# An eight-core streaming-encoder block: first stage requeued, the second attention's prologue moved between the first attention's last steps, two barriers removed

## The chip, the cores and the metric

The kernel runs on the 8 cores of one Trainium2 chip, as one program per core with no communication between cores. The metric is the device time in microseconds (us) of the slowest core; lower is better. The engines are called PE (TensorE, matmul), ACT (ScalarE), DVE (VectorE), POOL (GpSimd) and SP (SyncE). SP and POOL issue the DMAs here.

## The reference

One layer for BATCH 4, SEQ 2048, D_MODEL 2048 (8 stick-breaking heads and 8 latent heads of width 128, D_FF 5632):

```python
h = rmsnorm(x, g_attn_pre)
q_sb, k_sb, v_sb, c_q, c_kv, k_rope = split(h @ w_in)      # 1024, 1024, 1024, 512, 256, 64 columns
o_sb = stick_breaking_attention(q_sb, k_sb, v_sb)          # z = q.k*scale, s < t only
       # A = exp(log_sigmoid(z) + sum of -softplus(z) over the keys between s and t); o = A @ v
q = rmsnorm(c_q, g_cq) @ w_uq;  kv = rmsnorm(c_kv, g_ckv) @ w_ukv
o_mla = softmax((q_nope.k_nope + rope(q_rope).rope(k_rope)) * scale, block-causal by 64) @ v
x = x + rmsnorm(concat(rmsnorm(o_sb), rmsnorm(o_mla)) @ w_o, g_attn_post)
u = causal_depthwise_conv(rmsnorm(x, g_ffn_pre) @ w_up)    # width 3
x = x + rmsnorm((gelu(u_gate) * u_val) @ w_down, g_ffn_post)
```

## The kernel before

Two cores share a batch element. Each core reads all 2048 positions of its element as context, and owns four chunks of 256 positions (258 columns with a halo of two) for which it computes queries and output. The order on every engine is the order in which the program is written: each engine has one in-order queue, and semaphores tie the queues together. The stages are:

- **A, input** (`a_sp`, `a_pool`, `a_pe`, `a_act`, `a_dve`). `x_p` comes in tiles `xa`. ACT squares each (`square`, into `sq`), PE sums over the features with a matrix of ones (`ones`), ACT forms the reciprocal root as exp(-0.5 ln) (`rsqrt`, into `rsb`), and DVE writes the normed, transposed `xT` (`norm`). For each turn n of 512 positions PE makes the 256 kv-latent rows (`ckv`) and the rotary key (`wkr`, then a float32 `pairsum` matmul), DVE makes the angle table (`table`) of which ACT takes the sine (`sine`), and ACT and DVE together select the core's own positions into `xO` (`lower`, then `select`). Between these PE makes keys K, values V and queries Q of the first head, in the order of the list `F0` (`first`). Then the q latent is made from `xO` with `wcq` for four chunks s.
- **B, stick-breaking attention** (`b_pe`, `b_act`, `b_dve`, `b_pool`), 8 heads of 20 steps, t = 0 to 159, each step with two blocks of 128 keys. In step t PE makes scores `z(t)`, ACT `EZ` = exp(z), ACT `SP` = ln(1+EZ), PE the running sum (`cumulate`, and one step later `complete`), ACT `EC` = exp of it, DVE `Am` = EZ*EC, PE `weigh` with V. ACT's order in a step is EZ(t), EC(t-1), SP(t). Projection units of the next head are spread between these over 40 half steps by `unit_sched`; after each unit DVE copies its PSUM bank (6 or 7, in turn) out. Heads 0 to 5 have K, Q and V units, head 6 has K and Q, head 7 one small sum ("SS").
- **C, latent attention** (`c_pe`, `c_act`, `c_dve`, `c_pool`). A prologue of NP = 28 units (16 `vm`, 4 each of `qn`, `qr`, `kn`) makes the values of four heads and queries and keys of head 0; then 160 steps of scores, exp and weighting.
- **D** and **E**, the output projection with the second norm, and the feed-forward part, which the change leaves alone but for one wait on `hflag`.

Between stages stands `barrier()`, at which all five engines wait for each other. SBUF is given out by an arena: a tile that takes the place of another may be loaded only when that one is no longer read. In B three lines set the pace of ACT:

```python
if t >= 2:
    act.wait_ge(s_am, t - 1)                                             # Am(t-2) done
act.activation(EZ[t % 2][:], psA[:, 0:2, 0:CH], AF.Exp).then_inc(s_ez, 1)
```

Of the kernel before, what the change touches and what calls it, by code (L numbers as in the profile page):

```python
# [90 lines left out]
def build_program():  # L91
# [6 lines left out]
    x_p = din("x_p", [16, 128, 16, 128])  # L98
# [69 lines left out]
    s_const, s_cset = sem("const_loaded"), sem("const_set")  # L168
# [59 lines left out]
    qT = [AR.alloc("qT0", [128, 4, CHP], BF16)]

    def a_sp():  # L230
        def load(p):
            if p >= 3:
                sp.wait_ge(s_nrm, p - 2)
            sp.dma_start(out=xa[p % 3][:], in_=x_p.ap()[p]).then_inc(s_xa[p % 3], 16)

        load(0)
        load(1)
        sp.dma_start(out=hf[:], in_=hf_d.ap()).then_inc(s_const, 16)
        sp.dma_start(out=sel[:], in_=sel_d.ap()).then_inc(s_const, 16)
        sp.dma_start(out=pairsum[:], in_=psum_d.ap()).then_inc(s_const, 16)  # L240
        for p in range(2, 16):
            load(p)
            if p in (4, 8, 12):
                sp.wait_ge(s_tab, 2 * (p // 4))
                sp.dma_start(out=tmpi[:], in_=bass.AP(pos_ctx, (p // 4) * 512, [[0, 128], [1, 512]])).then_inc(s_pos, 16)

    def a_pool():
        pool.dma_start(out=wckv[:], in_=wckv_d.ap(), max_dma_last_dim=8192).then_inc(s_wckv, 16)
        pool.dma_start(out=wkr[:], in_=wkr_d.ap(), max_dma_last_dim=8192).then_inc(s_wkr, 16)
# [15 lines left out]
    def a_pe():  # L265
        def ones(p):
            if p >= 16:
                return
            pe.wait_ge(s_sq, p + 1)
            if p >= 2:  # L270
                pe.wait_ge(s_ln, p - 1)
            for k in range(16):
                r = mm(PS(p % 2, 0, 128), cbf[:, ONES, :], sq[p % 2][:, k, :], start=(k == 0), stop=(k == 15))
            r.then_inc(s_one, 1)
# [31 lines left out]
        pe.wait_ge(s_const, 80)  # L306
        for p in range(4):
            ones(p)
        for n in range(4):
# [10 lines left out]
            ones(4 * n + 6)  # L320
# [1307 lines left out]
```

## Time and profile before

| | us |
|---|---|
| median of 3 runs | 2102.33 (2101.03 to 2222.73) |
| the profiled execution | 2095.68 |
| its span on the slowest core (core 6) | 2094.6 |
| spans of the 8 cores | 2078.6 to 2094.6 |
| PE busy | 1865.8 (89%) |
| DVE busy | 810.0 (39%) |
| ACT busy | 769.1 (37%) |
| DMA | 155.99 MB, mean 74 GB/s |

Times in rows count from the start of the span. A row of the timeline gives start, length, engine, line, operation, output<-input, and in brackets how long the engine had been idle and what released it. Stage A with the wait behind it reaches to 275.74, B to 700.79, the prologue of C to 733.79, its steps to about 981; D and E take the rest.

### The profile page before, as it was taken

How to read it: one execution, taken by the hardware profiler on the slowest of the kernel's cores; microseconds unless marked ns; L12 is line 12 of the kernel's file. 1: busy time of each engine (PE TensorE's matmuls, PEld its weight loads, DVE VectorE, ACT ScalarE, POOL GpSimd, SP SyncE). 2: the span in 40 equal slices, each digit the busy share in tenths (PEclk: the TensorE clock that was granted, in tenths of full speed). 3: DMA queues.
4: the chain of work that ended last, by engine and by line, in shares of the span. 5: the costliest groups of instructions: out<-in, count | busy, mean ns of one | idle time of the engine just before them, and what ended most of it. 6: DMA issues, size and time to landing. Idle time of an engine off the chain costs nothing.

```text
span 2094.6 us, 36903 instructions; the slowest of 8 cores (2078.6 to 2094.6 us)
## 1 busy us (share of the span) xinstructions
PE 1865.8 (89%) x13904; PEld 1329.8 (63%) x13904; DVE 810.0 (39%) x1242; ACT 769.1 (37%) x1252; POOL 96.4 (5%) x185
## 2 busy tenths in 40 slices
PE   0585979999998588998998999999999998999994
PEld 0352857777774266675445888888888886444442
DVE  1785024444444433332565444444444443011032
ACT  1453246666667244554555222222222221011010
POOL 0000000000000000000000000000000010000000
PEclk9997989999999899999999999999999999999997
DMA  6443040211110453002334444344344454744445
GB/s 133 125 132 71 1 74 12 41 21 32 21 22 1 81 94 54 8 8 74 109 121 125 77 82 71 72 81 81 65 78 82 74 94 94 133 78 74 81 121 181
DMA packets 39467, 155.99 MB, mean 74 GB/s; under 512 B 4344, under 2 KB 5752, under 8 KB 34808
## 3 DMA queue, kind: packets, MB, share of 16 engines
q0 software_dynamic: 28048, 97.00, 26.9%
q1 hardware_dynamic: 11248, 56.62, 8.7%
q8 instruction: 117, 1.92, 0.4%
q14 instruction: 54, 0.44, 0.1%
HBM read 233.83 MB, written 16.78 MB: 120 GB/s over the span
## 4 chain that ended last, share of the span: by engine, by line
PE 76%; ACT 6%; DMA 6%; DVE 6%; issue 4%; SPq 0%; DVEq 0%; ACTq 0%; POOL 0%; POOLq 0%
PE psA L1332 14%; PE psB L1332 14%; PE psA L1447 6%; PE psB L1447 5%; PE psB L656 4%; PE psB L661 4%; DMA out<-xo 3%; PE psA L1130 2%; PE psB L658 2%; PE psA L1132 2%; DVE Am L808 2%; DVE xT L491 2%; PE psB L288 1%; DMA pairsum_s<-pairsum 1%; ACT EC L772 1%
## 5 line engine op out<-in xcount | busy, mean ns | idle before, releaser
L1332 PE MATMUL psA<-h2T,wu 128*128 128x258 bf16 x2752 | 309.7, 273 | 0.6 <-DVE Y L1367 0.6
L1332 PE MATMUL psB<-h2T,wu 128*128 128x258 bf16 x2752 | 309.7, 273 | 0.0
L1332 PEld LDWEIGHTS psA<-h2T,wu 128*128 128x128 bf16 x2752 | 269.2, 98 | 34.3 <-issue 0.9
L1332 PEld LDWEIGHTS psB<-h2T,wu 128*128 128x128 bf16 x2752 | 269.3, 98 | 33.5
L808 DVE TENSOR_TENSOR Am<-EZ,EC 128x516 bf16<-128x516 f32 x160 | 111.5, 697 | 233.8 <-ACT EC L772 233.8
L1343 ACT ACTIVATE A<-psB,gp_s 128x1032 f32<-128x1032 f32 x44 | 53.4, 1213 | 253.0 <-PE psB L1332 250.6
L1008 ACT ACTIVATE Pm<-psA 128x516 bf16<-128x516 f32 x160 | 95.6, 597 | 137.9 <-PE psA L967 68.5
L1343 ACT ACTIVATE A<-psA,gp_s 128x1032 f32<-128x1032 f32 x44 | 53.3, 1211 | 213.2 <-PE psA L1332 209.4
L1359 DVE SCALAR_TENSOR_TENSOR A<-psB,gp_s,A 128x1024 f32<-128x1024 f32 x44 | 56.5, 1283 | 186.2 <-ACT A L1343 186.2
L758 ACT ACTIVATE EZ<-psA 128x516 f32<-128x516 f32 x160 | 96.0, 600 | 86.9 <-DVE Am L808 66.7
L1447 PE MATMUL psA<-wdp,G 128*128 128x512 bf16 x528 | 122.1, 385 | 5.9 <-DVEq L165 5.9
L656 PE MATMUL psB<-xT,wk 128*128 128x512 bf16 x448 | 118.5, 385 | 3.7 <-DMA wk<-wk_p 2.6
L772 ACT ACTIVATE EC<-psA 128x516 f32<-128x516 f32 x160 | 95.7, 598 | 64.6 <-PE psA L717 64.4
L1447 PE MATMUL psB<-wdp,G 128*128 128x512 bf16 x528 | 119.3, 379 | 0.0
L1359 DVE SCALAR_TENSOR_TENSOR A<-psA,gp_s,A 128x1024 f32<-128x1024 f32 x44 | 56.5, 1284 | 136.0 <-ACT A L1343 136.0
L1466 ACT ACTIVATE junkF<-psA 128x512 bf16<-128x512 f32 x16 | 9.6, 597 | 247.6 <-PE psA L1447 216.6
L778 ACT ACTIVATE SP<-EZ 128x516 bf16<-128x516 f32 x160 | 100.4, 627 | 0.1
L661 PE MATMUL psB<-wv,xT 128*128 128x256 bf16 x768 | 99.4, 272 | 0.0
L1447 PEld LDWEIGHTS psA<-wdp,G 128*128 128x128 bf16 x528 | 52.2, 99 | 70.3 <-issue 9.8
L1447 PEld LDWEIGHTS psB<-wdp,G 128*128 128x128 bf16 x528 | 51.7, 98 | 62.3
L1478 DVE TENSOR_TENSOR y<-psA,gfp_b 128x512 f32<-128x512 f32 x12 | 8.3, 692 | 214.1 <-ACT junkF L1466 214.1
L698 PE MATMUL psA<-qT,kT 128*128 128x258 bf16 x320 | 69.8, 274 | 16.3 <-DMA msk<-msb 9.2
(225 smaller groups left out, 2794.6 us busy)
## 6 DMA issues: line engine op xcount, KB each, us to landing
wu<-wup_p POOLq DMA_DIRECT2D x88, 512.0 KB, 7.0
wdp<-wdn_p POOLq DMA_DIRECT2D x44, 512.0 KB, 5.3
xa<-x_p SPq DMA_DIRECT2D x16, 1024.0 KB, 6.1
wo<-w_o POOLq DMA_DIRECT2D x4, 2048.0 KB, 15.2
xr<-x_own SPq DMA_DIRECT2D x8, 1024.0 KB, 7.7
x1s<-yv SPq DMA_DIRECT2D x8, 1024.0 KB, 4.8
xo<-x1s SPq DMA_DIRECT2D x16, 512.0 KB, 4.9
out<-xo SPq DMA_DIRECT2D x16, 512.0 KB, 5.6
```

The costliest lines, as they stand in the source:

```text
L656: r = mm(PS(b, 0, 512), wk[:, i, :], xT[:, i, n * 512:(n + 1) * 512], start=(i == 0), stop=(i == 15))
L661: r = mm(PS(b, 256 * (i // 16), 256 * (i // 16) + 256), xT[:, k, t * 128:(t + 1) * 128], wv[:, k, :], start=(k == 0), stop=(k == 15))
L698: r = mm(PS(c, 0, CH), kT[h % 2][:, kb * 128:(kb + 1) * 128], qT[h % 2][:, s, 0:CH], start=True, stop=(mi is None))
L758: act.activation(EZ[t % 2][:], psA[:, 0:2, 0:CH], AF.Exp).then_inc(s_ez, 1)
L772: act.activation(EC[:], psA[:, 2:4, 0:CH], AF.Exp).then_inc(s_ec, 1)
L778: act.activation(SPt[t % 2][:], EZ[t % 2][:], AF.Ln, bias=1.0).then_inc(s_spl, 1)
L808: dve.tensor_tensor(Am[i % 2][:], EZ[i % 2][:], EC[:], ALU.mult).then_inc(s_am, 1)
L1008: act.activation(Pm[t % 3][:], psA[:, b:b + 2, 0:CH], AF.Exp, scale=SC_ML).then_inc(s_p, 1)
L1332: r = mm(PS(4 * hh + s, 0, CH), wu[i][hh][:, k, :], h2T[:, k, s, 0:CH], start=(k == 0), stop=(k == 15))
L1343: act.activation(A0[hh][:, :, 0:CH], PST(4 * hh)[:, :, 0:CH], AF.Identity, scale=gp[:, CW2 + col:CW2 + col + 1], bias=gp[:, CB + col:CB + ...
L1359: dve.scalar_tensor_tensor(A1[hh][:], U[:, :, 1:257], gp[:, CW1 + col:CW1 + col + 1], A0[hh][:, :, 2:CH], ALU.mult, ALU.add).then_inc(s_t1, 1)
L1447: r = mm(PS(tb, 0, 512), G[:, c, tb * 128:(tb + 1) * 128], wdp[cc][:, q, :], start=(c == 0), stop=(c == NCT - 1))
```

## The change

1. `x_p` comes in 32 tiles of 128x(4x256) in a ring of seven, in place of 16 tiles of 128x(16x128) in a ring of three; `square`, `ones`, `rsqrt` and `norm` work on 256 positions. `norm` issues 128 instructions of 256 columns in place of 256 of 128.
2. The constants have semaphores of their own, so that `table(0)` waits for `gp` and the positions alone. POOL issues its first weights after x tile 2 has landed, `wk` and `wv` after the first quarter of `norm(0)`. SP issues the positions of a later table, and with them the x tiles behind, after the table before is done.
3. The order in a turn is new: `table(n+1)` and `select(n)` come last on DVE, `lower(n)` and the squares of the next group come after `sine(n+1)` on ACT. K2, V4, V5 move into turn 2, K3, V6, V7 and the Q units between the q-latent chunks.
4. The barriers A|B and B|C go. `msk`, and `wk`, `wv`, `wq` of the next head, are loaded at the end of stage A; `wuv`, `wuq`, `wuk` and `mskm` after the last Q unit of head 6.
5. C's 28 prologue units become units of head 7 in B, one in each half step from 11 to 38; the SS unit of head 7 moves into C.
6. `EZ` has three buffers: EZ(t) waits for Am(t-3).

```diff
-    x_p = din("x_p", [16, 128, 16, 128])
+    x_p = din("x_p", [32, 128, 4, 256])
...
+        for n in range(1, 4):
+            sp.wait_ge(s_tab, 2 * n)
+            sp.dma_start(out=tmpi[:], in_=bass.AP(pos_ctx, n * 512, [[0, 128], [1, 512]])).then_inc(s_pos, 16)
+            for p in range(8 * n, 8 * n + 8):
+                load(p)
+        sp.dma_start(out=hf[:], in_=hf_d.ap()).then_inc(s_hf, 16)
+        sp.wait_ge(s_nrm, 32)
+        sp.wait_ge(s_one, 32)
+        sp.dma_start(out=msk[:], in_=msb_d.ap()).then_inc(s_msk, 16)
...
     def a_pool():
+        pool.wait_ge(s_xa[2], 16)
         pool.dma_start(out=wckv[:], in_=wckv_d.ap(), max_dma_last_dim=8192).then_inc(s_wckv, 16)
...
-        pool.wait_ge(s_nrm, 16)
-        pool.wait_ge(s_one, 16)
+        pool.wait_ge(s_nrm, 32)
+        pool.wait_ge(s_one, 32)
         pool.dma_start(out=wcq[:], in_=wcq_d.ap(), max_dma_last_dim=8192).then_inc(s_wcq, 16)
...
         for n in range(4):
-            table(n + 1)
-            norm(4 * n + 4)
-            select(n)
-            norm(4 * n + 5)
+            g = 2 * n + 2
+            norm(g)
             dve.wait_ge(s_kr, n + 1)
...
-            norm(4 * n + 7)
+            norm(g + 1)
+            table(n + 1)
+            select(n)
...
-    barrier()
...
+            units += [(h, "vm", n) for n in range(16)] + [(h, kind, n) for kind in ("qn", "qr", "kn") for n in range(4)]
...
                     if h == 7:
-                        q = 10 + i // 4
+                        q = 10 + j
...
+        pe.wait_ge(s_f0e, len(F0))
+        pe.wait_ge(s_cqn, 16)
...
-                if t >= 2:
-                    act.wait_ge(s_am, t - 1)
-                act.activation(EZ[t % 2][:], psA[:, 0:2, 0:CH], AF.Exp).then_inc(s_ez, 1)
+                if t >= 3:
+                    act.wait_ge(s_am, t - 2)
+                act.activation(EZ[t % 3][:], psA[:, 0:2, 0:CH], AF.Exp).then_inc(s_ez, 1)
...
     def c_pe():
-        for u in range(NP):
-            if u >= 4:
-                pe.wait_ge(s_mue, u - 3)
-            munit_mm(u, pro_bank(u))
         pe.wait_ge(s_mml, 16)
+        pe.wait_ge(s_pje, len(units))
+        pe.wait_ge(s_ez, NT)
+        pe.wait_ge(s_ec, NT)
+        for c in range(2):
+            pe.wait_ge(s_oc[c], 16)
```

How the instructions stand. First PE at the end of stage A, before: the last kv-latent turn (L303, L318), and then K2, V4, V5 (L283, L288) ahead of the q latent (L345).

```order
L303 MATMUL psA<-xT_43,wckv_60 128x512 x32
L318 MATMUL psB<-xT_43,wkr_59 128x512 x16
L324 MATMUL psB<-sqk_67,cbf_s 128x512
L325 MATMUL psB<-sqk_67,cbf_s 128x512
L330 MATMUL psB<-krt_66,pairsum_s 128x512
L283 MATMUL psB<-xT_43,wk_48 128x512 x16
L288 MATMUL psB<-wv_49,xT_43 128x256 x64
L345 MATMUL psA<-xO_44,wcq_76 128x258 x64
```

The same place on PE after the change: K2, V4, V5 (L303, L308) stand ahead of the last turn (L323, L340).

```order
L303 MATMUL psB<-xT_43,wk_48 128x512 x16
L353 MATMUL psB<-krt_73,pairsum_s 128x512
L308 MATMUL psB<-wv_49,xT_43 128x256 x64
L323 MATMUL psA<-xT_43,wckv_53 128x512 x32
L340 MATMUL psB<-xT_43,wkr_52 128x512 x16
L347 MATMUL psB<-sqk_74,cbf_s 128x512
L348 MATMUL psB<-sqk_74,cbf_s 128x512
L353 MATMUL psB<-krt_73,pairsum_s 128x512
L367 MATMUL psA<-xO_44,wcq_83 128x258 x64
```

K2, V4 and V5 moved ahead of the last turn, and K3 stands behind the first q-latent chunk. Next ACT in the first turn of stage A after the change, from the second kv-latent square (L437) on: sine (L408), lower (L412) and the four squares of the next group (L389) follow each other.

```order
L437 ACTIVATE sqk_74<-psA 128x512
L397 ACTIVATE rsb_24_66<-psA,eps_t 128x256
L399 ACTIVATE rsb_24_66<-rsb_24_66 128x256
L444 ACTIVATE rbk_75<-psB,eps_t 128x512
L446 ACTIVATE rbk_75<-rbk_75 128x512
L420 ACTIVATE kT_8_50<-psB 128x512
L450 ACTIVATE krT_46<-psB 128x512
L408 ACTIVATE CS_29_71<-tang_68 128x512
L412 ACTIVATE xO_44<-xT_43,sel_s 128x16x256
L389 ACTIVATE sq_19_61<-xa_14_56 128x1024
L389 ACTIVATE sq_20_62<-xa_15_57 128x1024
```

Before, the squares stood between the kv-latent steps, one whole tile at a time, and `lower` stood ahead of the kv-latent logarithm (L423). Last, PE in a step of head 7 in B: after the change a unit of `vm` (L720) stands behind the scores and another behind the weighting.

```order
L771 MATMUL psA<-qT_41_1914,kT_39_1912 128x258 x2
L720 MATMUL psB<-wuv_64_1937,ckvnT_45 128x512 x2
L782 MATMUL psA<-SP_48_1921,cbf_s 128x258 x2
L790 MATMUL psA<-SP_49_1922,cbf_s 128x258 x2
L800 MATMUL psB<-Am_51_1924,vv_40_1913 128x258 x2
L720 MATMUL psB<-wuv_64_1937,ckvnT_45 128x512 x2
```

Before, the same step held the scores (L698, and L700 where a mask is added), the two sums (L709, L717) and the weighting (L727) alone, and the 28 units stood in one block behind the last step.

## Rows read from the trace of the kernel before

**Rows 1.** Stretches: length, busy PE, PEld, DVE, ACT, POOL, then clock, DMA share, GB/s.
```profile
0.00:47.50 47.50, 0.00 (x0) 0.00 (x0) 4.75 (x9) 3.80 (x4) 3.10 (x12) 1.00 0.74 147
275.70:611.60 335.90, 332.72 (x2628) 253.22 (x2629) 138.63 (x250) 211.13 (x379) 7.81 (x14) 0.99 0.18 31
611.60:654.80 43.20, 41.78 (x312) 28.60 (x312) 20.69 (x39) 33.98 (x64) 0.00 (x0) 1.00 0.01 2
654.80:700.80 46.00, 29.91 (x186) 12.54 (x184) 18.19 (x35) 34.36 (x66) 0.00 (x0) 1.00 0.01 1
1156.00:1757.00 601.00, 598.74 (x5444) 532.33 (x5441) 270.43 (x213) 144.72 (x129) 44.40 (x84) 1.00 0.41 75
```

**Rows 2.** DMA issues of the first 50 us: count, KB each, us to landing.
```profile
tmpi<-pos_ctx SPq DMA_DIRECT2D x1, 256.0 KB, 8.5
gp_s<-gp SPq DMA_DIRECT2D x1, 196.0 KB, 2.8
```

**Rows 3.** DMA issues of the whole page.
```profile
xa<-x_p SPq DMA_DIRECT2D x16, 1024.0 KB, 6.1
```

**Rows 4.** Timeline of stage A: first table, first sine, first kv-latent matmuls.
```profile
38.01 0.55 DVE L473 TENSOR_SCALAR tang<-tmpi,gp_s 128x512 f32<-128x512 int32 x1 [38.01 <-DMA pairsum_s<-pairsum]
...
43.69 1.28 ACT L385 ACT_TABLE_LOAD   x1 [43.69 <-DVE tang L484]
...
73.26 5.24 PE L303 MATMUL psA<-xT,wckv 128*128 128x512 bf16 x16 [7.27 <-DVE xT L491]
```

**Rows 5.** Groups by line, stage A: count, busy us, mean ns, idle before.
```profile
L491 DVE SCALAR_TENSOR_TENSOR xT<-xa,gp_s,rsb 128x128 bf16<-128x128 f32 x256 | 68.3, 343 | 18.3 <-ACT rsb L376 18.3
L366 ACT ACTIVATE sq<-xa 128x2048 bf16<-128x2048 f32 x16 | 30.2, 1895 | 7.9 <-DMA xa<-x_p 7.9
L389 ACT ACTIVATE xO<-xT,sel_s 128x4096 bf16<-128x4096 bf16 x4 | 14.8, 3696 | 0.0
L510 DVE SCALAR_TENSOR_TENSOR CSo<-CS,sel_s,CSo 128x256 f32<-128x256 f32 x4 | 1.9, 479 | 0.0
```

**Rows 6.** The tile wcq: landing time of its one DMA.
```profile
DMA to landing us min/median/max: 18.2/18.2/18.2
```

**Rows 7.** Timeline of the end of stage A and the start of B.
```profile
214.70 7.20 PE L345 MATMUL psA<-xO,wcq 128*128 128x258 bf16 x64
...
264.22 1.67 DVE L537 SCALAR_TENSOR_TENSOR cqnT<-psA,gp_s,rbk 128x258 bf16<-128x258 f32 x4 [9.66 <-ACT rbk L454]
...
275.74 3.57 PE L656 MATMUL psB<-xT,wk 128*128 128x512 bf16 x8 [2.60 <-DMA wk<-wk_p]
...
282.84 0.27 PE L698 MATMUL psA<-qT,kT 128*128 128x258 bf16 x1
```

**Rows 8.** Timeline of the last steps of B.
```profile
695.40 0.60 ACT L758 ACTIVATE EZ<-psA 128x516 f32<-128x516 f32 x1 [0.44 <-DVE Am L808]
...
695.89 0.59 ACT L772 ACTIVATE EC<-psA 128x516 f32<-128x516 f32 x1
696.37 0.64 ACT L778 ACTIVATE SP<-EZ 128x516 bf16<-128x516 f32 x1
...
697.26 0.38 PE L717 MATMUL psA<-SP,cbf_s 128*128 128x258 bf16 x2 [0.24 <-ACT SP L778]
...
697.79 0.60 ACT L772 ACTIVATE EC<-psA 128x516 f32<-128x516 f32 x1 [0.79 <-PE psA L717]
698.56 0.70 DVE L808 TENSOR_TENSOR Am<-EZ,EC 128x516 bf16<-128x516 f32 x1 [1.21 <-ACT EC L772]
...
700.03 0.76 DVE L798 COPY ob<-psB 128x258 f32<-128x258 f32 x2 [0.77 <-PE psB L727]
```

**Rows 9.** Timeline of C's prologue on PE and DVE, and the first score.
```profile
715.69 10.76 PE L914 MATMUL psB<-wuv,ckvnT 128*128 128x512 bf16 x32 [13.35 <-DMA wuv<-wuv_p]
...
721.93 6.07 DVE L935 CAST vm<-psB 128x512 bf16<-128x512 f32 x10 [0.16 <-PE psB L914]
...
733.79 0.27 PE L966 MATMUL psA<-qn,kn 128*128 128x258 bf16 x1 [1.46 <-DVE kn L933]
```

More of the change, by code:

```diff
@@ L225, in build_program @@
     wcq = AR.alloc("wcq", [128, 16, 512], BF16)
     wq = AR.alloc("wq", [128, 16, 128], BF16)
+    qT = [AR.alloc("qT0", [128, 4, CHP], BF16)]
+    msk = AR.alloc("msk", [128, NMS, CHP], BF16)
+    AR.release("wkr", "wckv")
     cqnT = AR.alloc("cqnT", [128, 4, 4, CHP], BF16)
-    qT = [AR.alloc("qT0", [128, 4, CHP], BF16)]
+    s_msk = sem("msb_loaded")
     def a_sp():
         def load(p):
[L232 to L241, printed above, removed]
-            load(p)
-            if p in (4, 8, 12):
-                sp.wait_ge(s_tab, 2 * (p // 4))
-                sp.dma_start(out=tmpi[:], in_=bass.AP(pos_ctx, (p // 4) * 512, [[0, 128], [1, 512]])).then_inc(s_pos, 16)
+            if p >= NXA:
+                sp.wait_ge(s_nrm, p - NXA + 1)
+            sp.dma_start(out=xa[p % NXA][:], in_=x_p.ap()[p]).then_inc(s_xa[p % NXA], 16)
+        for p in range(8):
+            load(p)
+            if p == 3:
+                sp.dma_start(out=sel[:], in_=sel_d.ap()).then_inc(s_const, 16)
+                sp.dma_start(out=pairsum[:], in_=psum_d.ap()).then_inc(s_const, 16)
+        for n in range(1, 4):
[7 more added lines that the diff above has]
+        sp.dma_start(out=msk[:], in_=msb_d.ap()).then_inc(s_msk, 16)
@@ L265, in a_pe, with ones @@
     def a_pe():
-        def ones(p):
-            if p >= 16:
+        def ones(g, q):
+            if g >= 8:
                 return
+            p = 4 * g + q
             pe.wait_ge(s_sq, p + 1)
[L270 to L273, printed above, removed]
+            if q == 0 and g >= 2:
+                pe.wait_ge(s_ln, g - 1)
+            for k in range(4):
+                r = mm(PS(g % 2, 0, 256), cbf[:, ONES, :], sq[p % 4][:, k, :], start=(q == 0 and k == 0), stop=(q == 3 and k == 3))
             r.then_inc(s_one, 1)
@@ L319, in a_pe @@
             r.then_inc(s_kr, 1)
-            ones(4 * n + 6)
+            for q in range(4):
+                ones(g + 1, q)
             pe.wait_ge(s_cks, 2 * n + 2)
@@ L433, in a_act @@
             sine(n + 1)
-            if n < 2:
+            lower(n)
+            square(g + 2)
+            if n < 3:
                 first(3 * n + 1)
                 first(3 * n + 2)
-        for u in (6, 7, 8):
-            first(u)
+        u = 9
         for s in range(4):
@@ L544, in build_program @@
     a_dve()
-    barrier()
-    AR.release("wcq", "rsb0", "rsb1", "wkr", "wckv", "tmpi", "tang", "tflg", "CS0", "CS1", "krt", "sqk", "rbk")
+    AR.release("wcq", "rsb0", "rsb1", "tmpi", "tang", "tflg", "CS0", "CS1", "CSh", "krt", "sqk", "rbk")
     kT.append(AR.alloc("kT1", [128, S], BF16))
@@ L614, in build_program @@
     place = unit_sched()
-    s_msk = sem("msb_loaded")
+    s_mml, s_wo = sem("mml_loaded"), sem("wo_loaded")
+    s_wm = [sem(f"wm_loaded{i}") for i in range(2)]
+    s_wuv, s_wuv1 = sem("wuv_loaded"), sem("wuv1_loaded")
     s_pj, s_pje = sem("proj_matmul"), sem("proj_evac")
@@ L745, in b_pe @@
                     unit_mm(u, i)
[L746 to L750 removed]
     def b_act():
+        act.wait_ge(s_cso, 4)
+        act.wait_ge(s_cqn, 16)
         for t in range(NT + 3):
@@ L1026, in c_dve @@
     def c_dve():
-        for u in range(NP):
-            munit_evac(u, pro_bank(u))
         for t in range(NT + 4):
```

320 lines of the change are left out of this document (171 added, 149 removed).

## The prediction, made before the change was run

> **What bounds the kernel now.** I read the stretches first [rows 1]. In the first 47.5 us PE does nothing, while the DMA engines are busy to 0.74. From 275.70 to 611.60 (B, heads 0 to 5) PE is busy 332.7 of 335.9 us: a step costs 335.9/120 = 2.80 us and PE sets it. In head 6 PE is still at 41.8 of 43.2; in head 7 at 29.9 of 46.0, so something else sets it there. C's prologue lies between the last ob copy of B (700.79) and the first score of C (733.79); its first matmul waits 13.35 us for `wuv` [rows 8, 9]. D and E (600 of 601 us in the stretch shown) are not touched. So the change can earn in three places: stage A with the wait behind it (0 to 275.7), the last 40 steps of B, and the prologue.
>
> The timeline says what ends each wait. `table(0)` starts at 38.01, released by `pairsum` landing, a constant it does not read [rows 4]. The first kv-latent matmul starts at 73.26 [rows 4]. Behind stage A the q latent is normed by 265.9 (264.22 + 1.67), the first K unit of B waits for `wk` until 275.74, and the third step starts only at 282.84 since PE comes back at half clock (8 matmuls in 3.57 us) [rows 7].
>
> **Start of stage A.** The positions are issued second, at about 1.5, and land 8.5 later, `gp` in 2.8 [rows 2]: table(0) can start at 10. It lasts 43.69-38.01 = 5.7, table load 1.28 and sine some 0.6 [rows 4], four half-size squares 4x0.95 = 3.8 [rows 5]; sum, ln and exp I put at 2.5. norm(0) then starts at 24. A group of 256 positions costs 16 instructions: a 128-column one costs 68.3/256 = 0.267 from start to start, 256 columns take 0.479-0.343 = 0.136 more [rows 5], so 0.40 each and 6.4 us a group.
>
> From there the DMA engines decide. In 47.5 us they wrote 147x47.5 = 7.0 MB at 0.74 busy [rows 1], so 0.20 MB/us when they have work. The first kv matmul now stands on PE behind the sums of three groups, x tiles 0 to 11: 6.3 MB, with them `wckv` and `wkr` (1.6 MB), constants (0.6) and most of `wk` and `wv`, which compete (1.3): 9.8 MB, 49 us. Bounds: 42, if the later weights stay out of the way; 56, if all of them and the x tiles behind come in equal shares. I take 49, the measured rate; before it was 73.26.
>
> **A turn.** DVE makes the next table only after the second norm, and ACT squares the next group only behind sine and `lower`, and PE's next kv matmul stands behind the sums of those squares. So a turn is one long chain. A 512-column matmul costs twice a 258-column one, 2x7.04/64 = 0.22 [rows 7], 16 of them 3.45. Chain: three such blocks 10.3; half clock in the first, 5.24-3.45 = 1.8 [rows 4]; sums of the second group and of the kv squares 2.3; ln and exp 1.4 and two 512-column DVE steps 1.3 (about 0.6 each, as the copies [rows 9] and EZ [rows 8]); norm 6.4; table 5.7; load and sine 1.9; `lower` 3.7; squares 3.8 [rows 5]. That is 38.6. One wait comes on top: SP issues the next x tiles behind the positions, which wait for table(n+1). 196 KB land in 2.8 and 1024 KB in 6.1 [rows 2, 3], so 0.25 MB/us behind a fixed 2 us: four tiles (2.1 MB) need 10.4 and the positions 1.0. Squares would have ended 1.9+3.7+3.8 = 9.4 after the table; now 11.4 + 0.95 for the last square, so 2.9 late, less the part of the ring that is loaded ahead; I take 2.3. A turn is 41.
>
> The Trainium skill, "DMA: Bandwidth & Descriptors", section "Anatomy of one DMA", fits a DMA as 2.0 us plus its bytes at 436 GB/s. The 1024 KB row (6.1 us) is slower than the 4.4 this gives. By the page the four tiles land in 7 us, the wait of 2.3 vanishes in both turns, and my total would be 4.6 lower; I go by the row.
>
> **End of stage A.** Two full turns: kv matmul of turn 2 at 49+82 = 131. The last norm ends at 131 + 10.3+1.8+2.3+1.4+1.3+6.4 = 154.5. `wcq` is issued then and lands in 18.2 [rows 6]; `msk` now shares the engines (0.66 MB, 2.6 us): 176. PE meanwhile has K2, V4, V5, the last turn: 3x3.45+2.3 for the rest of turn 2, then 3.45+2+7, then 3x3.45 and some 4.5, so done at 131+43 = 174; the new wait for `wcq` is 2 us. From the first q-latent matmul to the last cqnT took 265.9-214.7 = 51.2 [rows 7]; the same units lie between now, in another order, and Q2, Q3 cover the last norm: 50. First score of B at 226.
>
> No barrier, `msk` and `wk` there (issued after K3, some 40 us earlier), PE warm: the third step starts at 226+2x2.8 = 231.6 against 282.84. **Saved: 51.2**, with bounds 38 (start 56, turns of 43, `wcq` 5 us later) and 65 (start 42, turns of 38).
>
> **The last 40 steps of B.** EZ(t) waits 0.44 us for Am(t-2) [rows 8]; in heads 0 to 5 PE is full, so nothing comes of it. In head 7 the next loop is SP, running sum, EC, SP: 0.64, 0.25 to PE's L717, 0.53 to EC, 0.48 to the next SP = 1.90 [rows 8]. A step there is 2.05 now (the loop EC 0.77, Am 0.70, 0.09, EZ to EC 0.49 [rows 8]); EC also has one buffer, which holds EC to 0.77+0.70+0.09 = 1.56, less than 1.90. Head 6: its PE work is 64 K and 64 Q matmuls, 64x0.22+64x0.11 = 21, plus some 180 of 0.11 = 20: 41, against 43.2: at best -2. Head 7: 14 steps get two units each, PE +0.86 on about 1.0, DVE two copies of 0.61 [rows 9] beside Am 0.61: both 1.85. Bounds: 1.90 a step (nothing) and 2.80 a step, that of heads 0 to 5. Nearest is the sum 1.85 with little slack, so 2.1. Head 7: 6x1.9+14x2.1 = 40.8 against 42.7, the other steps' ob copies kept. **Saved: 2** after a reserve; bounds +6 and -10.
>
> Their weights are issued after head 6's last Q unit, near half step 37 (651 on the old clock), and land, as before, within 13 [rows 9]; the first `vm` unit stands at t=145.5, 666. They are hidden with 2 us to spare.
>
> **The prologue.** The score of C waits for the last ob copies, which end at 700.79 [rows 8]; before, it came at 733.79 [rows 9]. **Saved: 33.0**; the units' price is in the term above. The bounds are narrow: the moved SS unit, nine tiny matmuls, is under 1 us. The barriers themselves are inside these differences.
>
> **Sum.** 51.2+2+33.0 = 86.2. The profiled execution took 2095.68, its span 2094.6, the median of the runs 2102.33, 6.7 above. So 2009.5 as a profile, **2016** as a median.
>
> **Rivals.**
> - *The turn is shorter* (0.12). If DVE's own work sets a turn, it is 2x6.4+0.6+1.3+5.7+6 = 26.4 plus waits, say 32: two turns give 18 more, 1998. For: ACT and PE have room. Against: the order on ACT, where the squares stand behind `lower` and `sine`.
> - *The units slow head 7* (0.12). A DVE copy ahead of Am, or a unit ahead of the running sum, lengthens the chain; 14 steps at 2.80 cost 14x0.70 = 10: 2026. For: two in-order engines at 1.85 of 2.1. Against: DVE sits idle 1.21 us before Am, waiting for EC [rows 8].
> - *The weights are late* (0.12). `wcq` is issued late and everything behind it waits; `wq` and `msk` go out beside it. If it lands in 36 in place of 18.2 [rows 6], stage A loses 18: 2034.
> - *The third buffer does nothing* (inside the forecast): head 6 and 7 at 2.05 give 2 to 4 us less.
> - *Slower* (0.02). PE, with fewer pauses, is granted less clock. Behind stage A some 1750 us are PE's; 86 us are lost when the mean clock there falls from 0.97 to 0.92. Against it: the 601 us in which PE never pauses ran at 1.00 [rows 1].
> - *Most of it is lost again* (0.04), to something that no row shows, and the time ends within 2%.
>
> **Numbers.** The forecast has 0.58, with its own range 1998 to 2034 from the bounds above. The range over the cases, leaving out some 2 in 10, is 1990 to 2040. Two per cent, about what a measurement of this kernel tells from no change, is 42 us: faster by more 0.94, within 0.04, slower 0.02.
>
> **What would show it.** First kv matmul near 49, the next two 41 apart; a short PE wait for `wcq`; first score of B near 226 with no DMA wait; heads 0 to 5 at 2.80 a step; in the last 40 steps EZ released by PE or nothing, no longer by Am, at 1.9 to 2.2; C's first score within 1 us of the last ob copy; D and E as long as before. I am wrong if a turn is under 36 or over 46, if `wcq` costs over 8 us, or if the steps of head 7 go to 2.8.

## The result, and the profile after

The changed kernel took 2023.28 us in its profiled execution (span 2022.2, core 2) and 2025.64 in the next one; against the kernel before on the same chip its ratio is **0.963, with a 95% interval of 0.959 to 0.967**: 3.7% faster. The forecast was 2016 with a range of 1990 to 2040, and a profile of 2009.5. The median of its four runs is 2051.92, above that range, because two of the four (2078.2 and 2239.93) fell on executions in which cores of one die were granted less clock, as 2222.73 and a later 2314.6 did of the kernel before; all comparisons below leave such runs out. Saved were 72.4 us between the two profiles, where 86.2 were forecast.

The ledger, from the two profiled executions (each on its slowest core):

| stretch | before | after | saved | forecast | saved, mean of 8 cores |
|---|---|---|---|---|---|
| start to third step of B | 282.84 | 245.20 | 37.6 | 51.2 | 37.2 |
| third step to last `ob` copy done | 417.95 | 418.14 | -0.2 | 2 | 0.1 |
| last `ob` copy to first score of C | 33.0 | 0.14 | 32.9 | 33.0 | 30.8 |
| C | 245.0 | 246.3 | -1.3 | 0 | -1.2 |
| D and E | 1115.8 | 1112.4 | 3.4 | 0 | -0.8 |

The last column compares each core with itself and adds up to 66.1. The other 6.3 of the 72.4 come from setting core 6 of the kernel before, whose D and E were the longest of its cores, against core 2 of the kernel after.

The stretches of the kernel after, core 2 (columns as in [rows 1]):

```profile
0.00:54.70 54.70, 11.63 (x49) 5.37 (x50) 17.60 (x41) 16.88 (x19) 3.09 (x12) 1.00 0.92 216
54.70:245.20 190.50, 151.99 (x973) 97.63 (x972) 90.76 (x184) 81.10 (x110) 3.10 (x5) 0.89 0.32 79
245.20:573.20 328.00, 324.89 (x2603) 249.45 (x2602) 138.00 (x250) 209.15 (x377) 7.79 (x14) 1.00 0.16 27
573.20:615.70 42.50, 41.77 (x314) 28.81 (x312) 20.63 (x40) 35.00 (x65) 1.61 (x4) 1.00 0.01 2
615.70:663.30 47.60, 37.38 (x260) 21.35 (x258) 33.35 (x64) 35.29 (x67) 4.15 (x7) 0.98 0.25 50
```

Heads 0 to 5 and head 6 are as [rows 1] had them: PE full. The start is full of DMA (0.92 of the engines, 216 GB/s, against 0.74 and 147), so it is the transfers that set it. Stage A behind it has PE at 152 of 190.5 us: that is where idle time is left.

The positions have two issues in this stretch, which land in 11.7 in the median ([rows 2] had one, 8.5); the first, issued at 1.5, is there by 9.12. `wcq` lands in 18.8 ([rows 6]: 18.2). The DMA issues of the first 55 us, core 2: count, KB each, us to landing:

```profile
xa<-x_p SPq DMA_DIRECT2D x15, 512.0 KB, 11.6
wckv<-wckv_p POOLq DMA_DIRECT2D x1, 1024.0 KB, 13.0
wv<-wv_p POOLq DMA_DIRECT2D x1, 1024.0 KB, 22.1
tmpi<-pos_ctx SPq DMA_DIRECT2D x2, 256.0 KB, 11.7
wkr<-wkr_p POOLq DMA_DIRECT2D x1, 512.0 KB, 16.1
wk<-wk_p POOLq DMA_DIRECT2D x1, 512.0 KB, 12.5
```

On VectorE the first table starts when the positions land, at 9.12 (forecast 10; [rows 4]: 38.01), and the first norm at 24.14 (forecast 24):

```profile
9.12 0.55 DVE L492 TENSOR_SCALAR tang<-tmpi,gp_s 128x512 f32<-128x512 int32 x1 [9.12 <-DMA tmpi<-pos_ctx]
...
24.14 6.42 DVE L512 SCALAR_TENSOR_TENSOR xT<-xa,gp_s,rsb 128x256 bf16<-128x256 f32 x16 [9.41 <-ACT rsb L399]
```

The timeline of stage A on PE, where [rows 4] had the first kv-latent matmul at 73.26. Each turn begins with an L323 row:

```profile
54.68 8.20 PE L323 MATMUL psA<-xT,wckv 128*128 128x512 bf16 x32
...
92.79 1.01 PE L293 MATMUL psA<-sq,cbf_s 128*128 128x256 bf16 x4 [12.98 <-ACT sq L389]
...
98.10 8.67 PE L323 MATMUL psA<-xT,wckv 128*128 128x512 bf16 x32
...
137.43 2.17 PE L293 MATMUL psA<-sq,cbf_s 128*128 128x256 bf16 x8 [13.72 <-ACT sq L389]
...
142.26 3.19 PE L323 MATMUL psA<-xT,wckv 128*128 128x512 bf16 x7
```

So turns of 43.4 and 44.2 where I had 41, each with PE idle 13 us for the squares. Why the squares are late stands on ACT, same core, behind `lower` (L412):

```profile
85.78 3.69 ACT L412 ACTIVATE xO<-xT,sel_s 128x4096 bf16<-128x4096 bf16 x1
91.48 1.06 ACT L389 ACTIVATE sq<-xa 128x1024 bf16<-128x1024 f32 x1 [2.01 <-DMA xa<-x_p]
93.14 1.06 ACT L389 ACTIVATE sq<-xa 128x1024 bf16<-128x1024 f32 x1 [0.60 <-DMA xa<-x_p]
94.84 1.06 ACT L389 ACTIVATE sq<-xa 128x1024 bf16<-128x1024 f32 x1 [0.64 <-DMA xa<-x_p]
96.10 1.06 ACT L389 ACTIVATE sq<-xa 128x1024 bf16<-128x1024 f32 x1 [0.20 <-DMA xa<-x_p]
```

The four waits are 3.45 us (forecast: 2.3). The queue issued these tiles only behind the positions:

```profile
83.94 0.33 SPq L250 DMA_DIRECT2D tmpi<-pos_ctx  x1
84.36 18.54 SPq L241 DMA_DIRECT2D xa<-x_p  x8
```

In the slices of 0.6 us from 85.6 on the engines moved 31, 85, 85, 102, 150 and 174 GB/s, and only then 266 to 430. Here a rule that I set aside comes in: the Trainium skill, "DMA: Bandwidth & Descriptors", section "Anatomy of one DMA", has 2.0 us and then 436 GB/s, a fit that the page gives for transfers which GpSimd issues; these tiles are issued by SyncE. The trace comes near that rate (430 in two slices, 330 to 390 in most) once only x tiles move. What I derived from it, no wait at all, did not come: the waits are 3.45 us, with the positions ahead of the tiles.

The end of stage A, and the boundary to B that replaces [rows 7]:

```profile
186.40 8.99 PE L367 MATMUL psA<-xO,wcq 128*128 128x258 bf16 x64 [1.17 <-DMA wcq<-wcq_p]
...
235.57 0.60 PE L375 MATMUL psB<-sqk,cbf_s 128*128 128x258 bf16 x4 [0.74 <-ACT sqk L465]
237.47 1.67 DVE L560 SCALAR_TENSOR_TENSOR cqnT<-psA,gp_s,rbk 128x258 bf16<-128x258 f32 x4 [8.80 <-ACT rbk L472]
240.43 0.27 PE L771 MATMUL psA<-qT,kT 128*128 128x258 bf16 x1 [0.73 <-ACT qT L418]
245.20 0.27 PE L771 MATMUL psA<-qT,kT 128*128 128x258 bf16 x1
```

In the first row there is a loss that my forecast did not hold. The granted clock, third figure from the end of a row, is at its lower level (0.50, that is 1.2 GHz) for the first 3.6 us of the q latent, after 12 us in which PE had paused for 1.83, 2.46 and 1.17 us; before (second row) it was 1.00 there, behind PE work without a pause. The first 64 matmuls take 7.9 to 9.2 us on the eight cores, and took 7.20 on all eight before.

```profile
186.40:190.00 3.60, 3.60 (x17) 2.51 (x18) 0.58 (x2) 3.11 (x1) 0.00 (x0) 0.50 0.21 42
```

```profile
214.70:222.00 7.30, 7.30 (x68) 6.40 (x66) 0.00 (x0) 1.76 (x5) 0.00 (x0) 1.00 0.00 0
```

At the boundary itself no DMA wait is left, and PE does the first steps at its upper clock: first score to third step 4.8 us, against 10.7 from 272.12 in the kernel before.

The last boundary, which replaces [rows 8] and [rows 9]:

```profile
661.75 0.59 PE L800 MATMUL psB<-Am,vv 128*128 128x258 bf16 x2 [1.53 <-DVE Am L880]
662.58 0.76 DVE L870 COPY ob<-psB 128x258 f32<-128x258 f32 x2 [0.98 <-PE psB L800]
...
663.48 0.38 PE L1005 MATMUL psA<-qn,kn 128*128 128x258 bf16 x1 [1.15 <-DVE ob L870]
...
663.65 0.42 PE L1006 MATMUL psA<-qr,krT 128*128 128x258 bf16 x1
```

The score starts 0.14 us after the copy ends. But a 258-column matmul lasts 0.42 there, against 0.27 at 245: the granted clock is 0.50, the lower level, in the second row, after a stretch in which PE was busy 2.63 of 6.40 us.

```profile
657.00:663.40 6.40, 2.63 (x16) 0.91 (x14) 3.92 (x8) 2.62 (x6) 2.56 (x4) 0.82 0.26 34
663.40:667.60 4.20, 4.12 (x19) 2.69 (x20) 1.39 (x5) 1.70 (x4) 0.00 (x0) 0.50 1.09 174
```

4.1 us of work at half speed lose some 2 us (an estimate), more than the 1.3 by which C grew; no run tests that this is why it grew.

### The profile page after: what moved, and what is told of

Read it like the earlier page. It is cut to its first block, busy times and chain, and to the rows that moved or that the text cites. A ratio compares the mean times of both kernels' runs of the same rounds, so it can differ in the third digit from the quotient of the medians.

```text
span 2022.2 us, 36567 instructions; the slowest of 8 cores (2017.1 to 2022.2 us)
## 1 busy us (share of the span) xinstructions
PE 1853.9 (92%) x13776; PEld 1323.2 (65%) x13776; DVE 793.4 (39%) x1118; ACT 770.0 (38%) x1252; POOL 96.4 (5%) x185
## 4 chain that ended last, share of the span: by engine, by line
PE 80%; DMA 7%; DVE 4%; ACT 4%; issue 3%; SPq 0%; DVEq 0%; ACTq 0%; POOLq 0%
PE psA L1369 15%; PE psB L1369 15%; PE psA L1484 6%; PE psB L1484 6%; PE psB L713 5%; PE psB L718 4%; DMA xa<-x_p 3%; DMA out<-xo 2%; PE psB L715 2%; PE psA L1166 2%; PE psA L1168 2%; PE psA L790 2%; PE psA L771 2%; PE psB L800 2%; PE psA L367 1%
## 5 line engine op out<-in xcount | busy, mean ns | idle before, releaser
L1380 ACT ACTIVATE A<-psB,gp_s 128x1032 f32<-128x1032 f32 x44 | 53.4, 1213 | 252.7 <-PE psB L1369 250.4
L830 ACT ACTIVATE EZ<-psA 128x516 f32<-128x516 f32 x160 | 95.9, 599 | 43.7 <-DVE Am L880 20.8
L293 PE MATMUL psA<-sq,cbf_s 128*128 128x256 bf16 x128 | 25.6, 357 | 72.2 <-ACT sq L389 72.1
```

What stands on the lines that cost most here:

```text
L830: act.activation(EZ[t % 3][:], psA[:, 0:2, 0:CH], AF.Exp).then_inc(s_ez, 1)
L1380: act.activation(A0[hh][:, :, 0:CH], PST(4 * hh)[:, :, 0:CH], AF.Identity, scale=gp[:, CW2 + col:CW2 + col + 1], bias=gp[:, CB + col:CB + ...
```

## The experiments

The time of a single run says little here, since runs were made on several chips (the kernel before took 2101 to 2102 us beside the changed kernel, 2091.8 with the first four experiments, 2104.5 to 2106.9 with the next three, 2089.3 to 2092.9 with the last two). So I compare stretches within a profile, as means over the eight cores, in us. "kv0" is the start of the first kv-latent matmul, "t0, t1, t2" the times from it to the next three, "q" from the first q-latent matmul to B's first EZ, "EZ(0)" its start; "heads 0-5", "6" and "7" run from EZ to EZ (of head 7, 19 steps), "tail" from the last EZ to the start of the last `ob` copy, "gap" from there to C's first score (so it holds the copy's own 0.4):

| kernel | kv0 | t0 | t1 | t2 | q | EZ(0) | heads 0-5 | 6 | 7 | tail | gap |
|---|---|---|---|---|---|---|---|---|---|---|---|
| kernel before | 72.3 | 37.2 | 35.8 | 35.5 | 57.6 | 270.9 | 337.5 | 43.2 | 40.6 | 5.2 | 31.4 |
| changed kernel | 54.0 | 43.4 | 43.6 | 25.1 | 54.4 | 238.4 | 332.2 | 42.4 | 41.3 | 5.8 | 0.6 |
| x tiles first | 51.3 | 39.7 | 39.1 | 24.8 | 55.1 | 228.6 | 332.1 | 42.5 | 41.3 | 5.8 | 0.6 |
| weights later | 45.3 | 47.0 | 43.7 | 24.9 | 54.7 | 234.1 | 332.1 | 42.5 | 41.3 | 5.8 | 0.5 |
| two exp buffers | 54.2 | 43.6 | 44.2 | 25.6 | 54.3 | 240.7 | 332.4 | 43.3 | 42.6 | 5.1 | 0.6 |
| prologue in a block | 54.5 | 43.7 | 43.9 | 25.3 | 54.1 | 239.3 | 332.1 | 42.5 | 37.7 | 26.7 | 0.6 |
| squares first | 50.8 | 27.0 | 35.3 | 32.5 | 54.6 | 216.8 | 332.2 | 42.4 | 41.3 | 5.8 | 0.6 |
| barriers back | 53.7 | 43.5 | 43.9 | 25.3 | 61.0 | 245.8 | 334.1 | 42.3 | 41.3 | 5.4 | 2.1 |
| four edits | 43.5 | 35.7 | 33.7 | 33.0 | 54.0 | 216.2 | 332.1 | 42.5 | 41.3 | 5.7 | 0.6 |
| barriers, `wq` behind | 53.4 | 43.6 | 44.0 | 25.1 | 54.6 | 238.9 | 332.2 | 42.3 | 41.3 | 5.5 | 2.1 |
| `wv` later | 44.3 | 34.6 | 27.1 | 34.2 | 53.8 | 210.6 | 332.1 | 42.4 | 41.3 | 5.7 | 0.6 |

(In "two exp buffers" cores 2 and 3 are left out: they reached EZ(0) 15 us after the others.) The first two turns of the changed kernel are 6 and 8 us longer than those of the kernel before; what it gains in stage A lies in the start, the third turn and the way from there to the q latent.

**x tiles first.** The positions move behind seven of the turn's eight x tiles:

```diff
         for n in range(1, 4):
+            for p in range(8 * n, 8 * n + 7):
+                load(p)
             sp.wait_ge(s_tab, 2 * n)
             sp.dma_start(out=tmpi[:], ...).then_inc(s_pos, 16)
-            for p in range(8 * n, 8 * n + 8):
-                load(p)
+            load(8 * n + 7)
```

> The changed kernel, with SP's order in stage A altered alone: seven of a turn's eight x tiles are issued ahead of the positions (which wait for the angle table), not behind them. In the changed kernel a turn of stage A (first kv-latent matmul to first kv-latent matmul) is 43 to 44 us, and the first squares of the next group wait 3.5 us in total for x tiles. Theory A (the turn is one chain of norm, table, sine, lower, squares and kv matmuls, with the late tiles on it): those waits go, the turns become about 40 and 41 us, and stage B starts some 7 us earlier (first EZ near 234 on a core where it is 241 now). Theory B (the DMA rate sets the turn): the tiles land no sooner, the turns stay at 43 to 44. Theory C (PE's own chain of kv matmuls, sums and copies sets it): the waits go, but the turn shrinks by under 1 us.

Measured 2013.56 us, as theory A had it. Turns of 39.7 and 39.1 against 43.4 and 43.6, EZ(0) 9.8 us sooner. The four squares stand back to back, with no wait (ACT, core 2):

```profile
82.82 3.69 ACT L413 ACTIVATE xO<-xT,sel_s 128x4096 bf16<-128x4096 bf16 x1
86.42 3.88 ACT L390 ACTIVATE sq<-xa 128x1024 bf16<-128x1024 f32 x4
```

So the queue's order cost 4 us in a turn and 2.7 at the start. The edit takes two things from in front of the tiles, SP's wait for the table and the 256 KB of positions, and no run parts them. Without it a turn is 39.4, and my chain without that wait came to 38.6: the chain was right, the wait was under-priced.

**Weights later.** `wk` and `wv` of the first head pair are issued when the twelfth x tile has landed, not at the first norm:

```diff
-        pool.wait_ge(s_nrm, 1)
+        pool.wait_ge(s_xa[4], 32)
         pool.dma_start(out=wk[:], ...
```

> The changed kernel, with the first head's wk and wv issued only after x tile 11 has landed, in place of after the first quarter of the first norm. In the changed kernel x tile 11 lands at 52.6 us, 11.6 us after its ring slot came free, and the first kv-latent matmul runs at 54.7. Theory A (the DMA engines are full there and the weights take a share from x): first kv-latent matmul near 48, and the lead of 6 to 7 us lasts to stage B, as wk and wv still land before K0 at about 62 to 68. Theory B (the ring slots, which wait for the norm, set it): under 1.5 us earlier. Theory C: the weights come late now, K0 or V0 waits for them, and the lead is gone by the second turn.

Measured 2020.07 us; the start is as theory A had it and a little more, but the lead does not last. The first kv-latent matmul comes at 45.3, 8.7 us sooner: these 1.5 MB ahead of their time cost more than the excess over my 49. But the first turn grows by 3.6, for the same bytes now meet the tiles of the next group. Half of the gain is kept (EZ(0) -4.3).

**Two exp buffers.** `EZ` in two tiles, with EZ(t) behind Am(t-2):

```diff
-                if t >= 3:
-                    act.wait_ge(s_am, t - 2)
-                act.activation(EZ[t % 3][:]
+                if t >= 2:
+                    act.wait_ge(s_am, t - 1)
+                act.activation(EZ[t % 2][:]
```

> The changed kernel with two EZ buffers in place of three, all else as it is. Heads 0 to 5: no change, 2.78 us a step, since PE is full. Theory A (the prediction): in heads 6 and 7 EZ waits again for the Am two steps back; steps without prologue units go back from 1.9 to 2.05 us, and with two units a step, where DVE has Am and two copies, the wait costs more: 3 to 6 us over the 40 steps. Theory B (rival: the third buffer bought nothing, PE and DVE set these steps with the units in them): under 1 us over the 40 steps.

Measured 2048.39 us on its slowest core, one of the two left out above; on the other six the third buffer is worth 0.8 in head 6 (before rounding) and 1.3 in head 7, and takes 0.7 back in the tail. That is 1.4 us, between the two theories. The loop I had worked out is there: with three buffers an unhindered step of head 7 is 1.91 us from EZ to EZ (8 of the 19 intervals on core 2 of the changed kernel are 1.90 or 1.91), with two it is 2.05, as before the change.

**Prologue in a block.** The units of the prologue stand at the first free place and then all at the last, in place of one per half step:

```diff
-                        q = 10 + j
+                        q = 10 if j == 0 else 39
```

> The changed kernel with the 28 prologue units of latent attention not spread over head 7's half steps but in one block in the last half step; their weights are still loaded during head 6 and 7. It tells what the spreading is worth apart from the early load. Theory A: head 7 falls from 41.3 to about 37.5 us for 19 steps (1.9 us a step and the output copies), the block then costs 28 copies of about 0.6 us, 17 us, on the path, so the kernel is about 13 us slower than the changed one: 2036 as a time, and of the 33 us that the change took out between the last output copy and the first score some 20 come from the early load alone. Theory B (the units cost head 7 as much as they hide): head 7 falls by 10 us or more and the kernel is under 7 us slower.

Measured 2041.89 us, 17 above the changed kernel where theory A had 13. Head 7 without its units takes 37.7, with them 41.3: they cost 3.6, not nothing. In a block they cost 20.9 in the tail. PE waits there for the copies of VectorE at each unit (core 2, two of the units):

```profile
656.23 1.19 PE L720 MATMUL psB<-wuv,ckvnT 128*128 128x512 bf16 x4 [0.45 <-DVE vm L748]
...
667.56 1.20 PE L722 MATMUL psB<-cqnT,wuq 128*128 128x258 bf16 x8 [0.19 <-DVE qn L750]
```

Head 7's 19 steps, tail and gap together were 77.2 before (40.6, 5.2 and 31.4); in a block they are 65.0, spread 47.7. So 12 us came with the early weights, the units' place ahead of the boundary and the third buffer (head 7 without units: 40.6 before, 37.7 here), and 17 with the spreading.

**Squares first.** On top of "x tiles first", ScalarE squares the next group before it makes the next table:

```diff
+            square(g + 2)
             sine(n + 1)
             lower(n)
-            square(g + 2)
```

> As the first run (x tiles 0 to 6 of a turn issued ahead of the positions), and ScalarE squares the next group before it does the sine and `lower` of the next table, not behind them. That run had turns of 39.0 to 39.4 us and the first EZ at 224.8 to 231.4. Theory A: the turn is one chain over ScalarE's order, so it loses the load and sine (1.9) and `lower` (3.7): turns of 33 to 34, first EZ 11 us earlier, at 214 to 220, time about 11 under the first run's 2013.6, so 2003. Theory B: the turn is set by VectorE or by the x tiles, which then come too late for squares that want them sooner: turns of 37 or more, first EZ at 222 or later, time 2010 or more, with a DMA wait ahead of the squares.

Measured 2001.77 us, EZ(0) 11.9 sooner than in "x tiles first" (core by core 213.5 to 218.5). The first turn fell further than expected, to 27.0: PE has no pause in it, from 51.02 to 78.14:

```profile
69.41 7.15 PE L309 MATMUL psB<-wv,xT 128*128 128x256 bf16 x64
76.40 1.91 PE L294 MATMUL psA<-sq,cbf_s 128*128 128x256 bf16 x16
78.14 2.11 PE L324 MATMUL psA<-xT,wckv 128*128 128x512 bf16 x9
```

The later ones are 35.3 and 32.5, the last 7.8 longer than it was. They hang on VectorE, which waits for `lower`, then does its own half of the same selection (`xO`), and has the next norm behind that (core 2):

```profile
120.40 4.49 DVE L536 SCALAR_TENSOR_TENSOR xO<-xT,sel_s,xO 128x4096 bf16<-128x4096 bf16 x1 [4.32 <-ACT xO L413]
124.80 6.42 DVE L513 SCALAR_TENSOR_TENSOR xT<-xa,gp_s,rsb 128x256 bf16<-128x256 f32 x16
```

Both theories are in it: the order on ScalarE was the chain, and with it gone VectorE and the last x tile (ACT waits 3.78 for it at 130.66) are next.

**Barriers back.** A barrier of all engines behind stage A and another behind B, with the early loads and the moved prologue kept:

```diff
     a_dve()
+    barrier()
...
     b_dve()
+    barrier()
```

> The changed kernel with a barrier of all engines put back behind stage A and another behind the stick-breaking stage, its early weights and its moved prologue kept. Theory A: the 33 us at the second boundary came from the moved prologue and the weights alone; a barrier costs only the drain of the engines, under 1.5 us at each place: last ob copy to C's first score 1 to 2 us (0.6 now), first score of B to third step unchanged within 1, time 2024 to 2028. Theory B: the barrier itself holds several us, as it keeps PE from running ahead and puts the issues behind it late: 5 us or more at one of the two, time 2032 or more.

Measured 2035.28 us. At the second place it costs 1.5 (gap 2.1 against 0.6), less 0.4 in the tail, as theory A had it; at the first 6.6 in q and 1.9 more up to head 6: the size that theory B had, from a cause that the next run looks for. PE, core 2:

```profile
246.71 0.37 PE L772 MATMUL psA<-qT,kT 128*128 128x258 bf16 x1 [7.39 <-POOLq L165]
246.87 0.42 PE L774 MATMUL psA<-msk,cbf_s 128*128 128x258 bf16 x1
...
247.52 3.52 PE L714 MATMUL psB<-xT,wk 128*128 128x512 bf16 x8
```

What released it was GpSimd's queue, and what that had just done was issue the second `wq`; the tile's landing time stands under it:

```profile
239.87 0.55 POOL L274 DMA_DIRECT2D wq<-wq_p  x1 [21.66 <-PE psB L314]
```

```profile
DMA to landing us min/median/max: 6.0/6.0/6.0
```

239.87 + 6.0 is 245.9, just ahead of 246.71. On all eight cores the first score comes 0.88 us after this landing, whether that took 5.0 or 6.0 us. That asked for a test of its own.

**Barriers, `wq` behind.** The same, but GpSimd issues that `wq` behind the first barrier:

```diff
-        pool.wait_ge(s_f0, len(F0))
-        pool.dma_start(out=wq[:], in_=wq_d.ap()[1], ...
...
     barrier()
+    pool.wait_ge(s_f0, len(F0))
+    pool.dma_start(out=wq[:], in_=wq_d.ap()[1], ...
```

> The run with the two barriers, with one thing moved: GpSimd issues the second `wq` behind the first barrier, not ahead of it. With it ahead, the first barrier held TensorE 7.4 us (first score of B at 246.71, last unit's end about 239.3), `wq` was issued at 239.87 and landed 6.0 later. Theory A: a drain of GpSimd waits until the transfer that it has just issued has landed, so the barrier costs that landing: now it holds TensorE 1.5 to 2.5 us as the second barrier does (2.1), the clock stays at its upper level, and the first EZ comes 5 to 7 us sooner on the last q-latent matmul's clock. Theory B: the barrier is dear in itself there (five engines, TensorE falling to the lower clock level), and the hold stays 6 us or more.

Measured 2023.75 us. The hold is gone, as theory A had it (0.98 to 1.01 us on the eight cores; PE, core 2):

```profile
235.00 0.27 PE L772 MATMUL psA<-qT,kT 128*128 128x258 bf16 x1 [0.98 <-ACTq L165]
```

q is 54.6 and heads 0 to 5 take 332.2, both as without a barrier. The clock behind the barrier was 0.52 for 4.3 us in the run before (first row) and is 1.00 here (second):

```profile
246.70:251.00 4.30, 4.29 (x14) 1.86 (x15) 0.00 (x0) 1.23 (x2) 0.00 (x0) 0.52 0.01 2
```

```profile
235.00:239.00 4.00, 3.95 (x23) 2.34 (x25) 0.00 (x0) 1.89 (x4) 0.55 (x1) 1.00 0.65 101
```

At this boundary a barrier costs what GpSimd has in flight ahead of it: 0.2 us with nothing, 8.5 with one 512 KB transfer. First score to third step is 4.8 us with this barrier as without one, so it was not the missing barrier that made these steps short. Before, they waited for `msk` and `wk` (to 272.12 and 275.74), which are now loaded early.

**Four edits.** "Squares first" and "weights later" together, and in q-latent steps 0 to 2 one rotary unit in front of PE's wait for the squares (and the same on ScalarE; PE's part):

```diff
+            if s < 3:
+                first(u)
+                u += 1
             pe.wait_ge(s_cqs, 4 * (s + 1))
```

> Four edits of stage A on the changed kernel: x tiles ahead of the positions, squares ahead of sine and `lower`, the later weights issued only once the third x tile slot has been filled twice (the edit of the second run), and the first rotary unit of q-latent steps 0 to 2 placed in front of PE's wait for the squares rather than behind it. Theory A (a chain in the turns, crowding at the start, waits of some 0.75 in the q-latent steps): first kv matmul at 45, turns of 33 to 35, q-latent shorter by 2: first EZ near 208 to 212 against 234 to 241 in the changed kernel, time near 1996, ratio to the kernel before 0.950 +- 0.003. Theory B (each edit's gain is lost as the one before shows it: the second run gained 9 us at the start and kept 3 to 4): first EZ at 218 to 225, time 2005 to 2012, ratio near 0.957.

Measured 2000.24 to 2001.74 us, ratio 0.951 (0.948 to 0.953) on its chip. EZ(0) is at 216.2, between the two theories (212 and 218), and the ratio is theory A's. The start's 7.3 us are lost in the first turn, 35.7 for 27.0, where ACT waits for a tile that crossed `wk` and `wv` (core 0):

```profile
62.33 1.06 ACT L393 ACTIVATE sq<-xa 128x1024 bf16<-128x1024 f32 x1 [8.74 <-DMA xa<-x_p]
```

The filled waits brought 0.6 us (q 54.0 against 54.6), not 2.

**`wv` later.** The same, with `wv` behind x tile 15:

```diff
         pool.dma_start(out=wk[:], ...
+        pool.wait_ge(s_xa[1], 48)
         pool.dma_start(out=wv[:], ...
```

> The kernel with all four edits of stage A, and GpSimd issues `wv` only once x tile 15 has landed. There the first turn took 35.6 us, since ScalarE waited 8.7 us for tile 15, issued at 47.6 and landed 14.7 later beside `wk` and `wv` (issued at 43.2 and 43.7); without the late issue of the weights the same turn took 27.3. Theory A: `wv` crowds the tile: it lands about 5 to 6 us sooner, the first turn falls to 29 or 30, `wv` itself comes in time or 2 us late, the first EZ goes from 214.5 to 218.8 to 209 to 213, time near 1995. Theory B: the tile's wait moves to `wv` (the first V unit waits 5 us or more for it) or to a later turn, and the time stays at 2000 to 2002.

Measured 1994.14 to 1995.27 us, **ratio 0.954 (0.951 to 0.956)**, the best of all kernels by EZ(0), 210.6, and below the changed kernel's interval; that it is not below the ratio of "four edits" goes with the kernel before, which ran 14 us faster on this chip. Both theories are seen in one profile: the tile is waited for 3.3 us in place of 8.2 (ACT, core 2), and `wv` is now waited for too (PE, core 2), so the first turn gains 1.1 on average; 6.6 come in the second.

```profile
69.61 9.94 PE L310 MATMUL psB<-wv,xT 128*128 128x256 bf16 x64 [5.79 <-DMA wv<-wv_p]
```

## Why the prediction was right or wrong

**What failed is the term of stage A, 51.2 us, which measured 37.6.** Its parts:

- *First kv matmul at 49* came at 54.7. What was short is the bytes, not the rate. By then the engines had moved 216 GB/s x 54.7 us = 11.8 MB, not 9.8: 15 x tiles and not 12, all of `wk` and `wv`, and the second positions. The rate, 0.216 MB/us, was a little above my 0.20. My upper bound, all in equal shares, was 56, and the measured case lies nearer to it; "weights later" gives 45.3 without `wk` and `wv`. Cost: 5.7.
- *A turn of 41* took 43.4 and 44.2. "X tiles first" shows 39.4 without the wait, so the chain of 38.6 was right to 1 us and the wait of 2.3 was 4. I had costed the positions at 1.0 us of DMA; with the x tiles queued behind them they held the stream at 31 to 174 GB/s for some 3.6 us. Cost: 5.6.
- *From the third kv matmul to the q latent, 45*, took 44.1, and 0.8 is gained: PE's work ahead was 43.0, as forecast, and its wait for `wcq` 1.2 against 2. The 43.0 is luck. The terms that I wrote for it add up to 40, and to 41.8 with the half clock of a turn's start; PE also paused 1.83 us for a square and 2.46 for the rotary key.
- *q-latent to first score, 50* took 54.0. To the last cqnT it is 52.7, against 51.2 before: the first 64 matmuls last 8.99 for 7.20 [rows 7], at the lower clock level for 3.6 us, where I had put the clock's loss at nothing. Another 1.3 go from there to the first score, with a wait of 0.73 for `qT`, where I had counted 1.2 as covered. Waits of 0.75 at the sums were not the price: "four edits" puts work into three of them, and gains 0.6. Cost: 4.0.
- *First steps of B*: 4.8 against 5.6, 0.8 gained. I had put "no barrier" beside the early `msk` and `wk` as a reason; "barriers, `wq` behind" has the same 4.8 with a barrier, so the missing barrier was not the reason. With this kernel's `wq` queued ahead of it, a barrier would have cost 8.5 us ("barriers back").

The sum of these, 5.7+5.6-0.8+4.0-0.8, is 13.7 against a miss of 13.6. The 37.6 lies just under the lower bound that I gave for the term, 38; but the conditions that I gave for that bound (7, 4 and 5 us) leave 35.2 of 51.2, so the bound was added up wrong. The start came out near its upper end and the turns beyond theirs. In both, transfers meet in the DMA engines, and I had taken the middle of each as if they were independent; that reading is mine, and no run tests it.

**The last 40 steps** were forecast at 2 saved and gave nothing. Both of its pieces came: without units, and with the third buffer (and the SS unit gone), head 7's 19 steps fell from 40.6 to 37.7, which is the step of 1.90 (measured 1.91) in place of 2.05, and the units put back 3.6 where 14 steps "at 2.1" held 2.8. What failed is the subtraction. My 40.8 counts no `ob` copies, while the 42.7 that it was taken from holds 1.7 us of them (20 steps of 2.05 are 41.0), and they stay: 37.7 is 19 steps of 1.91 and 1.4. With them my own sum saves 0.2 in head 7. Head 6 gained 0.7 where I had 2 at best, and the tail grew by 0.6. The rival at 2.80 a step, 10 us, was farther off.

**The prologue**, 33.0, measured 32.9 on these two cores and 30.8 on average. The block shows that this needs both halves of the edit.

**The rivals.** "The turn is shorter" did not happen in this kernel, for the reason given against it, the order on ScalarE; with the order changed it is what "squares first" measured (27.0, 35.3, 32.5, where I had put 32). "The weights are late" did not happen: 18.8 for 18.2. "Slower through the clock" did not: the mean granted clock is 0.971 to 0.979 after. The 3.4 us that D and E show on the two profiled cores are a difference between cores: on average over the eight they took 0.8 longer. The cores' D and E differ by up to 7 us within the profile before and 5 within the one after, and no experiment was made on it.

## What to carry to other kernels

When a stage fed by one queue is cut finer, list what stands in the queue between the tiles that the next wait needs: here 256 KB of positions, with their wait for a table, in front of four tiles cost 4 us a turn, and weights that landed over 20 us ahead of their use cost 9 at the start. Moving a load out of one wait moved it into the next three times in this study, so price a reorder by the first place that is still full, and keep half. Ahead of a barrier, look at what the queue of each engine has in flight before pricing the barrier itself.

## What the runs showed of the hardware

- A drain of GpSimd did not end before the transfer that it had issued had landed: PE was held 7.4 us with 512 KB in flight (landing 6.0), 1.0 with none, and on all eight cores its first matmul came 0.88 us after the landing.
- The same DMA engines moved x tiles at 330 to 390 GB/s and held 31 to 174 GB/s while the positions, one row broadcast to 128 partitions, were in the stream (3.6 us). It is not the broadcast alone: in "x tiles first", core 2, the same 256 KB, with no tile behind them, passed within the 2.4 us from 82.2 to 84.6, the engines busy to 0.38 where they had been busy to 0.79.
- PE came back at the lower clock level (258 columns in 0.42 us in place of 0.27) after a pause of 7.4 us; at the q latent (0.50 for 3.6 us) after 12 us with three pauses of 1.2 to 2.5; and also at C's first scores, after a stretch with PE busy 2.6 of 6.4 us and no single pause over 1.6. After one pause of 0.98 us at the first boundary it did not.
